# Decoder layer on eight cores: S5 products apart from each other, both gate halves behind u, retention behind them

### Which function is being tuned?

```python
h = rms_norm(x, norm1_g) * (1 + sc1) + sh1
z = h @ w_in                                   # q k v g u gate_r gate_s
ret, r_new = retention(rotary(q), rotary(k) * RET_DK ** -0.5, v, r0)
ret = rms_normalize(ret) * silu(g)
ssm, s_re, s_im = s5(u, ...)                   # diagonal complex state space
ssm = gelu(ssm); ssm = ssm * sigmoid(ssm @ w_glu)
merged = sigmoid(gate_r) * (ret @ w_br) + sigmoid(gate_s) * (ssm @ w_bs)
x = x + gt1 * (merged @ w_out)
h2 = rms_norm(x, norm2_g) * (1 + sc2) + sh2
x = x + gt2 * (square(relu(h2 @ w_up)) @ w_down)
```

### What was edited?

On TensorE, tile T's `state_S5` comes right behind the first half of the gate, then the second half, then the retention of tile T-1, and `out_S5` last. ScalarE and VectorE take their parts in a matching order. Besides, `load_toep` is issued earlier in tile 6, the load of `wGr` is split in two (tiles 13 and 15), and in pass 3 `Rn_F(2)` and `Vm_F(3)` come one tile earlier.

```diff
 # TensorE, pass 1
                 gate_1(T, 0)
-                ret_1(T - 1)
-                if T in WST_IT:
-                    tables_wst(WST_IT.index(T))
                 if s_begun(T) is not None:
                     ...
                     state_S5(s_begun(T), 0)
-                if s_ended(T) is not None:
-                    e.wait_ge(p_ts, n_g1(T) + 1)
-                    e.wait_ge(r_gs, T + 1)
-                    out_S5(s_ended(T), 2)
+                gate_1(T, 1)
+                ret_1(T - 1)
+                if T in WST_IT:
+                    tables_wst(WST_IT.index(T))
                 if T == PD + 1:
                     ret_dec()
                 if T == PD + 2:
                     state_S5d()
                 if T == PD + 4:
                     out_S5d()
-                gate_1(T, 1)
+                if s_ended(T) is not None:
+                    e.wait_ge(p_ts, n_g1(T) + 1)
+                    e.wait_ge(r_gs, T + 1)
+                    out_S5(s_ended(T), 2)
 # ScalarE, pass 1
+                if s_begun(T) is not None:
+                    Dsb_S5(s_begun(T), 0)
+                if T >= TG:
+                    ts_1(T, 1)
+                    store_ts(T)
                 if T >= 1 and T - 1 != PD:
                     squares_1(T - 1)
 ...
-                if s_begun(T) is not None:
-                    Dsb_S5(s_begun(T), 0)
-                if s_ended(T) is not None:
-                    gelu_S5(s_ended(T), 2)
 ...
                     Rb_1(T - 1)
-                if T >= TG:
-                    ts_1(T, 1)
-                    store_ts(T)
+                if s_ended(T) is not None:
+                    gelu_S5(s_ended(T), 2)
 # VectorE, pass 1
                 rot_1(T)
-                if s_ended(T) is not None:
-                    state_S5(s_ended(T))
 ...
                 gs_1(T)
+                if s_ended(T) is not None:
+                    state_S5(s_ended(T))
                 if T + 2 < NT:
                     front_xn(T + 2)
 # VectorE, pass 3
-                        if T != 1:
+                        if T not in (1, 2):
                             Rn_F(T)
                             if T % 4 < 3:
                                 Vm_F(T + 1)
-                        if T == 0:
-                            Rn_F(1)
-                            Vm_F(2)
+                        if T < 2:
+                            Rn_F(T + 1)
+                            Vm_F(T + 2)
                         end_F(T)
 # GpSimd, pass 1 (the waits on d_wG in pass 2 and 3 go from 32 to 48 and from 48 to 64)
-                    cast_load(e, wGr, w_in, d_wG, 2560, 3584)
+                    cast_load(e, wGr[:, 0:4, :], w_in[0:512, :], d_wG, 2560, 3584)
+                if T == 15:
+                    cast_load(e, wGr[:, 4:8, :], w_in[512:1024, :], d_wG, 2560, 3584)
 # SyncE, pass 1: ahead of load_x(T + 4) in tile 6, and no longer behind load_U8
+                if T == 6:
+                    load_toep()
                 if T + 4 < NT:
                     load_x(T + 4)
 ...
-                if T == 6:
-                    load_toep()
```

More of the change, by code:

```diff
@@ L1036, in gate_r @@
                 e.wait_ge(d_hTl[T % 3], (64, 128, 32)[T % 3] + 16 * (T // 3 + 1))
-                e.wait_ge(d_wG, 32)
+                e.wait_ge(d_wG, 48)
                 for hh in range(2):
@@ L1260, in down_pair @@
                 for n, c in enumerate(F_ORDER):
-                    e.wait_ge(d_wdn[c], 32 if c < 3 else 48)
+                    e.wait_ge(d_wdn[c], 32 if c < 3 else 64)
                     e.wait_ge(f_hid, 8 * c + 8)
```

### What does the profiler show before the change?

The page is one execution under the profiler, slowest core; times in us unless marked ns, Lnnn a source line. Parts: engine busy times, 40 slices in busy tenths (PEclk is TensorE's granted clock), DMA queues, the critical chain, the costliest instruction groups (busy, mean ns, idle before and its releaser), DMA issues.

```text
span 1060.1 us, 25795 instructions; the slowest of 8 cores (1044.1 to 1060.1 us)
## 1 busy us (share of the span) xinstructions
PE 974.1 (92%) x9348; PEld 607.4 (57%) x9348; DVE 528.9 (50%) x1022; ACT 399.7 (38%) x877; POOL 291.4 (27%) x276
## 2 busy tenths in 40 slices
PE   0278999999999899999999999999999999999997
PEld 0135767676767787777885444444444444444465
DVE  4774546866787488965654221332233223321332
ACT  1317776856665225544354520033102310232011
POOL 1766884544354135423334100000000000000000
PEclk9999999989999899999999999999999999999999
DMA  9998989779595987859899992510234014301331
GB/s 164 180 171 201 170 171 172 196 118 191 120 214 103 192 167 171 247 153 248 198 249 188 216 193 78 159 55 1 79 100 119 1 61 139 100 1 30 85 95 41
DMA packets 124347, 146.73 MB, mean 138 GB/s; under 512 B 53560, under 2 KB 83000, under 8 KB 124224
## 3 DMA queue, kind: packets, MB, share of 16 engines
q1 hardware_dynamic: 86592, 89.11, 29.8%
q0 software_dynamic: 30720, 45.62, 29.5%
q10 hardware_dynamic: 6912, 10.36, 2.8%
HBM read 148.46 MB, written 42.21 MB: 180 GB/s over the span
## 4 chain that ended last, share of the span: by engine, by line
PE 79%; DMA 12%; DVE 3%; issue 3%; ACT 2%; POOL 1%; SPq 0%; ACTq 0%; DVEq 0%; POOLq 0%
PE PS L1222 19%; PE PS L1239 17%; PE PS L729 5%; PE PS L748 5%; PE PS L774 5%; PE PS L1058 4%; PE PS L1102 4%; DMA arena<-w_in 4%; PE PS L1268 2%; PE PS L760 2%; PE PS L1144 2%; PE PS L1121 2%; DMA arena<-cols 1%; PE PS L1227 1%; ACT arena L1331 1%
## 5 line engine op out<-in xcount | busy, mean ns | idle before, releaser
L1222 PE MATMUL PS<-arena 128*128 128x512 bf16 x1024 | 222.2, 379 | 0.5 <-DVE arena L2101 0.5
L1239 PE MATMUL PS<-arena 128*128 128x512 bf16 x896 | 197.4, 381 | 0.0
L1222 PEld LDWEIGHTS PS<-arena 128*128 128x128 bf16 x1024 | 100.1, 98 | 120.8 <-issue 0.7
L1239 PEld LDWEIGHTS PS<-arena 128*128 128x128 bf16 x896 | 87.5, 98 | 103.6 <-issue 2.2
L2530 POOL TENSOR_TENSOR arena<-arena 128x1 f32<-128x1 f32 x17 | 9.6, 563 | 457.8 <-DVE arena L2239 432.2
L1630 ACT ACTIVATE arena<-PS 128x512 bf16<-128x512 f32 x136 | 80.1, 597 | 138.9 <-PE PS L1222 122.8
L2203 DVE TENSOR_TENSOR arena<-arena 128x512 bf16<-128x512 bf16 x136 | 57.2, 424 | 145.0 <-ACT arena L1630 144.7
L1331 ACT ACTIVATE arena<-PS,arena 128x128 bf16<-128x128 bf16 x256 | 92.9, 472 | 48.2 <-PE PS L703 28.3
L1636 ACT ACTIVATE arena<-arena 128x1024 bf16<-128x1024 f32 x16 | 16.9, 1056 | 224.0 <-DVE arena L2235 224.0
L2232 DVE TENSOR_TENSOR arena<-PS,arena 128x1024 f32<-128x1024 f32 x16 | 19.6, 1225 | 124.5 <-PE PS L1239 94.5
L729 PE MATMUL PS<-arena 128*128 128x512 bf16 x272 | 63.0, 386 | 9.7 <-DMA arena<-w_in 8.1
(11 more groups left out here) (204 smaller groups left out, 1462.9 us busy)
## 6 DMA issues: line engine op xcount, KB each, us to landing
arena<-xin SPq DMA_DIRECT2D x34, 512.0 KB, 9.5
x1d<-arena SPq DMA_DIRECT2D x17, 512.0 KB, 7.8
arena<-x1d SPq DMA_DIRECT2D x17, 512.0 KB, 5.9
arena<-w_in POOLq DMA_DIRECT2D x4, 2048.0 KB, 39.8
arena<-w_ada POOLq DMA_DIRECT2D x8, 1024.0 KB, 14.7
arena<-w_up POOLq DMA_DIRECT2D x8, 1024.0 KB, 17.8
arena<-w_down POOLq DMA_DIRECT2D x4, 2048.0 KB, 54.4
yout<-arena SPq DMA_DIRECT2D x16, 512.0 KB, 3.5
```

The source lines that it names most:

```text
L1222: ins = e.matmul(bank(2 + i % 4), lhsT=wup[pos // 4][:, k, pos % 4 * 128:(pos % 4 + 1) * 128], rhs=hTq[:, :, k, :], start=k == 0, stop=k == 7)
L1239: ins = e.matmul(bank(b + hf), lhsT=hid_of(g, j, f), rhs=wdn(f)[:, hf * 512:(hf + 1) * 512], start=n == 0 and f % 8 == 0, stop=n == 3 and ...
```

### What were the times without the change?

| | |
|---|---|
| median of 3 runs | 1058.33 us (1057.41 to 1062.42) |
| profiled execution | 1061.97 us, span 1060.1 us |
| spans of the cores | 1044.1 to 1060.1 us |
| TensorE matmul busy | 974.1 us, 92% |
| VectorE, ScalarE, GpSimd busy | 50%, 38%, 27% |
| granted TensorE clock, mean | 0.989 on the slowest core |
| chain that ended last | TensorE 79%, DMA 12%, VectorE 3%, issue 3% |

### What happened to the run time?

Change in run time: +1.4%.

The changed kernel takes 1073.58 us (median of 7, 1065.86 to 1080.82) beside 1059.96 us for the kernel before in the same comparison: a ratio of 1.0145, 95% interval 1.0116 to 1.0174. The profiled execution took 1065.86 us with a span of 1063.9 us, beside 1061.97 and 1060.1 us before. In four of the seven timed executions the cores of one or two pairs had a granted clock near 0.97, and these four are the ones from 1073 us up, so only a part of the 15 us is seen in the profiled one.

A forecast was written before the change was run, and what follows sets the result against it. TensorE was taken to bound the kernel where the change acts, leaving only gaps and the clock to give time back. The terms -2.4 + 0.7 + 1.1 - 1.4 - 0.6 = -2.6 us gave 1055.7 us, range 1050.5 to 1061.

The forecast's parts named there:

- The 2.42 us wait at tile 9: Pass 1, tile 9: TensorE's wait for the masked scores before tile 8's retention is covered by S5 and gate products, -2.4 us.
- The gate waits 0.4 to 1 us for the copy of u at tile 9: Tile 9: TensorE reaches the gate's second half at about 209.9, before u's copy ends at 210.3; counted as +0.7 us.
- the decode transpose 1.1 us for its copy: Tile 9: the decode output's transpose directly follows the retention and needs ScalarE's copy, 0.59 us plus hand-over; about +1.1 us.
- Half of the clock's loss: Stretch around tile 9, granted clock 0.89, loss 2.7 us: S5 and retention products no longer form one block, -1.4 us.
- The wait at tile 11: Pass 1, tile 11: the wait for the gate's tanh goes because out_S5 comes later, -0.6 us.
- Everything else should have room: Pass 1: retention results come 1.8 us later, but their next user is a whole tile's projections away; no cost counted.
- The moved loads and the order of pass 3: gate_r's second half lands just before pass 2; pass 3's reordered states feed nothing TensorE waits for; no cost counted.
- The rival that the prediction named: Pass 1: u's copy comes too late, 13 tiles pay 0.5 us each, gate_r load 3 us late; about 1065 us, chance 0.15.

### Why was the prediction wrong?

The main cause of the measured loss is the new place of the gate's second half, ahead of the retention and the Wst transposes. With that half put back to the end of the tile and everything else of the change kept, the kernel took 0.9967 of the time before in place of 1.0145, and pass 1 went from 252.0 to 237.2 us (241.5 before). The waits that the new place opened are, on the slowest core, 4.1 us of the gate for the copy of u, 3.0 us of the q products behind the Wst transposes, and 5.0 us on bank 7; all three kinds were gone in that run. It put the tanh of this half on ScalarE back too, so the place on TensorE and that on ScalarE are shown together. The 1.8 us of gate products had been a cover between producers and users on the other engines, used once in every tile; the change spent it ahead of the retention, where only tile 9 needed it.

- *The 2.42 us wait at tile 9 goes.* Right. The scores came 4.7 us before their use, and the wait was gone. The run with the gate's half last again lost the wait as well, so the move of VectorE's state work and the S5 product ahead suffice for it: tile 9 took 19.3 us there, 23.1 with the whole change, 22.7 before.
- *The gate waits 0.4 to 1 us for the copy of u at tile 9, and the decode transpose 1.1 us for its copy.* The mechanism was right, the first size too small: 1.79 and 0.93 us. The forecast took the copy's end from the old schedule, but the chain ahead of it, normalisation, rotation, tanh of g, had itself moved later: the copy ended 14.7 us after the tile's first q product in place of 13.2. It also took 1.1 us for the S5 product ahead of the gate, which is its time before the change, in the stretch at half clock; at full clock it took 0.69 us. And the same wait stood at tiles 4 and 6, 0.98 and 1.13 us on the slowest core, where already before the change ScalarE had stood 1.4 and 2.8 us for GpSimd's rotary sum.
- *Half of the clock's loss comes back.* Right in size at tile 9: over two windows of 10 us there the granted clock was 0.91 and 0.75 before, a loss of 0.9 + 2.5 = 3.4 us, and 1.00 and 0.83 after, 1.7 us. But on the slowest core a fall of 3.4 us came in at tile 12, where TensorE stood 6.0 us for w_ada, so over pass 1 it lost 6.8 us (5.1 on the slowest core before). And the reason that the forecast gave, that S5 and retention products are no longer one block, is not borne out: with the gate's half last again they stand in one block, and the granted clock was 1.00 all through tile 9 on six of the eight cores. The wait of 2.42 us was gone there as in the changed kernel; whether that gave the clock back was not tried by itself. The size was in part luck.
- *The wait at tile 11 (0.6 us, for the gate's tanh) goes.* Right; the tile took 16.2 us in place of 17.4. With the gate's half last again, and so the S5 output ahead of it, the wait was back with 0.7 to 1.3 us.
- *Everything else should have room; the next user of the retention is a whole tile's projections away.* This step failed. The retention's output lies in bank 7, and in eleven of the tiles from 4 on that bank has a nearer user: the modulation product (tiles 4 to 8, 11 and 12) or the first GLU product (13 to 16) comes right behind the next tile's q and k products. They may write only once VectorE has normalised the retention; with 1.8 us less between, they waited 0.7, 0.9 and 0.6 us at tiles 4, 6 and 8 and 1.6 and 1.2 us at 14 and 16, 5.0 us in all on the slowest core. The other user that was not looked for is the q product behind the Wst transposes, 1.5 us each at tiles 4 and 6. With the gate's half behind the Wst transposes in tiles 4 and 6, the modulation and GLU products behind v and g, and the moved loads put back, the kernel took 0.9981 of the time before (interval 0.9951 to 1.0011).
- *The moved loads and the order of pass 3 do no harm.* Right for the changed kernel, where putting them back left 1.0163 (interval 1.0108 to 1.0219); gate_r's weights were never waited for. But not harmless in themselves: with the old order in tiles 4 and 6, TensorE reached the first S5 product earlier and stood up to 13.4 us for its input, queued behind toep; with the gate's half last in every tile it was up to 2.3 us on five cores.

The rival that the prediction named (the 1.8 us slip makes the copy of u too late) was the right kind of mechanism; it was spread evenly over 13 tiles, while the trace shows it at four (0.2 us at tile 3, 1.0 to 1.8 us at 4, 6 and 9), beside two waits it did not name. A further term is the wait of the modulation in tile 12 for its weights, w_ada, which is not the same on all cores (0 to 6.0 us; before, 1.0 us on one core). The load is issued behind the decode retention in tile 9, 25.9 us after that tile's first product and 26.5 before the change (medians of the cores), so not later. Tile 12 then began 29.7 us after the issue in place of 30.4, as tiles 10 and 11 became faster, and the last of the load's three parts landed 34.6 us after its own issue in place of 32.3 (31.4 to 38.6 and 26.7 to 35.8 over the cores). Why it took longer is open. With the gate's half last again three cores waited 1.4 to 2.8 us for it. No run moved that load.

What stays open is the rest of the size: pass 1 explains 10.5 us on the median core, the timed ratio is 15 us. In four of the seven executions the core with the lowest mean granted clock had 0.965 to 0.968, and these took 1073.6 to 1080.8 us, the other three 1065.9 to 1071.8. A lowest core of 0.965 to 0.969 was also seen in three of four executions with the loads and pass 3 put back and in five of eleven with the modulation and GLU products moved, but in none of 38 of the kernel before and in none of 34 of the variants that keep the old order in tiles 4 and 6 (two of the 38 came near, with 0.960 and 0.963). So this lower clock goes with the gate's half ahead of the retention in these two tiles; what in it brings the clock down, no run tells.

### What carries over to other kernels?

Products whose inputs are ready long before they start are cover, and moving them uncovers every pair that they stood between: list all users of each bank that the moved work's neighbours write, tile by tile, with the special tiles' users too, before calling the next use far away. Take the waits at an engine's end times only after shifting the whole chain ahead of them. Test a change of order in parts: here one part gained 0.3%, at the edge of its interval, and the other lost 1.8%, and an experiment that mended one wait showed nothing until the load it then ran into was mended with it.

### What did the runs show of the hardware?

VectorE's two state operations (L1978, both inputs in SBUF) took 1.11 and 1.75 us before the change, while GpSimd ran its rotary sum and product, and 0.66 and 0.68 us after the change, where GpSimd had only 0.55 us of work beside the first and was idle in the second. The rows of GpSimd in the kernel before, in that stretch:

```profile
205.68 1.28 POOL L2390 TENSOR_TENSOR arena<-arena 128x512 bf16<-128x512 f32 x1 [2.84 <-DVE arena L1869]
206.92 1.71 POOL L2392 TENSOR_TENSOR arena<-arena 128x512 f32<-128x512 f32 x1
208.78 1.30 POOL L2395 TENSOR_TENSOR arena<-arena 128x512 bf16<-128x512 f32 x1
```

After the change these three took 1.28, 1.27 and 1.04 us. So with the two engines taken apart the same work was 1.5 us shorter on VectorE and 0.7 us on GpSimd, which the forecast had not counted (in tiles 4 and 6 of the kernel before, where no such VectorE work stands beside them, GpSimd's last two took 1.27 and 1.04 us as well); what of it reached TensorE was not tried by itself. The Trainium skill, "SBUF — State Buffer", section "Who interferes with whom", says that a VectorE instruction with two SBUF inputs contends with a GpSimd instruction that reads SBUF; the rows here agree, and the size for this shape is theirs.
